# Products of constants and zeros ahead of twenty waits of TensorE, in an eight-core decoder layer

**Profile.** The page is one execution under the profiler, slowest core; times in us unless marked ns, Lnnn a source line. Parts: engine busy times, 40 slices in busy tenths (PEclk is TensorE's granted clock), DMA queues, the critical chain, the costliest instruction groups (busy, mean ns, idle before and its releaser), DMA issues.

```text
span 2878.2 us, 57110 instructions; the slowest of 8 cores (2840.0 to 2878.2 us)
## 1 busy us (share of the span) xinstructions
PE 2099.0 (73%) x19157; PEld 1727.6 (60%) x19157; DVE 1644.3 (57%) x3378; ACT 1333.2 (46%) x3162; POOL 158.6 (6%) x297
## 2 busy tenths in 40 slices
PE   3765555667677888768877697767876787788777
PEld 2544444555466667656766576656764676667666
DVE  1424554746346665776567665666566656665632
ACT  1444564356332663356435554356335633764231
POOL 1100000000000000000001001000001000000000
PEclk8877675789888999889988998889987998899888
DMA  9896898298875635683668455763667355735544
GB/s 184 199 227 147 199 201 215 96 208 186 154 207 188 210 111 178 221 264 111 198 216 258 153 181 198 242 226 107 207 220 250 131 176 199 260 111 195 190 137 171
DMA packets 147657, 541.91 MB, mean 188 GB/s; under 512 B 19200, under 2 KB 21456, under 8 KB 146496
## 3 DMA queue, kind: packets, MB, share of 16 engines
q1 hardware_dynamic: 117648, 412.06, 43.3%
q0 software_dynamic: 29728, 126.19, 20.7%
HBM read 541.78 MB, written 75.83 MB: 215 GB/s over the span
## 4 chain that ended last, share of the span: by engine, by line
PE 43%; DVE 19%; DMA 16%; issue 10%; ACT 9%; DVEq 1%; SPq 0%; POOL 0%; ACTq 0%; POOLq 0%
PE PS L445 20%; DMA wslot<-scr 6%; PE PS L454 6%; PE PS L2122 5%; DMA WA_p<-cmv 3%; DVE tmpA_p L1354 2%; DMA wslot<-w_in 2%; DMA scr<-wslot 2%; DMA XF_p<-sgdn 2%; DVE hnT_p L429 1%; PE PS L853 1%; PE PS L1620 1%; PE PS L1621 1%; DVE WA_p L1690 1%; DMA mkp<-OG_p 1%
## 5 line engine op out<-in xcount | busy, mean ns | idle before, releaser
L445 PE MATMUL PS<-hnT_p,wslot 128*128 128x256 bf16 x7424 | 950.3, 289 | 217.6 <-DVE hnT_p L429 67.0
L445 PEld LDWEIGHTS PS<-hnT_p,wslot 128*128 128x128 bf16 x7424 | 750.8, 103 | 361.8 <-issue 242.9
L1354 DVE SCALAR_TENSOR_TENSOR tmpA_p<-CIN_p,CF,tmpA_p 128x256 f32<-128x256 f32 x576 | 272.6, 483 | 185.4 <-ACT CIN_p L1291 143.0
L2122 PE MATMUL PS<-wslot,FA_p 128*128 128x256 bf16 x1408 | 180.1, 289 | 53.0 <-DVE FA_p L2231 38.6
L2231 DVE TENSOR_TENSOR FA_p<-tmpA_p,PS 128x256 bf16<-128x256 f32 x176 | 73.8, 419 | 204.5 <-PE PS L445 124.7
L2122 PEld LDWEIGHTS PS<-wslot,FA_p 128*128 128x128 bf16 x1408 | 142.1, 103 | 79.1 <-issue 56.4
L1620 PE MATMUL PS<-WA_p,WB_p 128*128 128x128 bf16 (+1 forms) x512 | 104.9, 262 | 63.5 <-ACT WA_p L1724 22.2
L454 PE MATMUL PS<-wslot,FA_p 128*128 128x256 bf16 x1024 | 136.1, 289 | 9.7 <-issue 5.3
L2176 ACT ACTIVATE tmpA_p<-PS 128x256 f32<-128x256 f32 x176 | 67.5, 383 | 159.9 <-PE PS L445 159.7
L454 PEld LDWEIGHTS PS<-wslot,FA_p 128*128 128x128 bf16 x1024 | 103.6, 104 | 36.8 <-issue 20.9
L1731 ACT ACTIVATE N_p<-PS 128x512 bf16<-128x512 f32 x96 | 57.1, 595 | 136.2 <-PE PS L1635 97.2
(11 more groups left out here) (436 smaller groups left out, 4358.7 us busy)
## 6 DMA issues: line engine op xcount, KB each, us to landing
wslot<-scr SPq DMA_DIRECT2D x652, 512.0 KB, 4.9
wslot<-w_in POOLq DMA_DIRECT2D x36, 512.0 KB, 15.2
scr<-wslot SPq DMA_DIRECT2D x36, 512.0 KB, 12.1
XF_p<-cmk POOLq DMA_DIRECT2D x32, 512.0 KB, 6.8
wslot<-scr SPq DMA_DIRECT2D x32, 384.0 KB, 5.9
ORX_p<-xp POOLq DMA_DIRECT2D x8, 1024.0 KB, 6.8
XF_p<-xp POOLq DMA_DIRECT2D x8, 1024.0 KB, 6.2
yp<-XF_p POOLq DMA_DIRECT2D x8, 1024.0 KB, 5.0
```

The lines of the kernel that those rows point to most:

```text
L445: ins = E.e.matmul(pb(b, ntok), lhsT=wv(t, k, ncols, j * 128, 128), rhs=src[:, k * ntok:(k + 1) * ntok], start=(k == 0), stop=(k == nk - 1))
L1354: E.e.scalar_tensor_tensor(out=CACC[r][:], in0=CIN[cc % 8][:, i:i + TB], scalar=cw[:, i * 24 + cc:i * 24 + cc + 1], in1=CACC[r][:], op0=AL ...
L2122: ins = E.e.matmul(pb(b, WC)[0:P.tw, :], lhsT=P.FA[:, kk * P.tb + tau * P.tw: kk * P.tb + (tau + 1) * P.tw], rhs=wv(tiles[g][1], k, WC, 0, ...
```

**Starting point.**

- time, median of 3: 2886.67 us
- profiled execution: its slowest core's span (also its time): 2878.2 us
- spans of the 8 cores: 2840.0 to 2878.2 us
- mean granted TensorE clock, core 0: 0.861
- TensorE matmul busy: 2099.0 us (73%), 19157 instructions
- VectorE, ScalarE busy: 1644.3 us (57%), 1333.2 us (46%)
- chain that ended last: PE 43%, DVE 19%, DMA 16%, issue 10%, ACT 9%

**Task.**

```python
h = rmsnorm(x, norm_mix_g)
rq, rk, rv, rg, qkv, z, bb, aa, ga, gb = split(h @ w_in)
o_r, s_ret = retention_chunked(rotary(rq), rotary(rk), rv, s_ret)       # 4 heads
y_a = (silu(rg) * groupnorm(o_r)) @ w_branch_a
gq, gk, gv = split(silu(causal_conv(qkv, conv_buf)))
o_g, s_gdn = gated_delta_chunked(l2norm(gq), l2norm(gk), gv, beta, g, s_gdn)   # 8 heads, a triangular solve per chunk
y_b = (rmsnorm(o_g) * silu(z)) @ w_branch_b
x = x + (sigmoid(ga) * y_a + sigmoid(gb) * y_b) @ w_out
x = x + cross_attn(rmsnorm(x), mk, mv, w_xq, w_xo)                      # 4 heads, 256 memory tokens
x = x + (silu(rmsnorm(x) @ w_gate) * (rmsnorm(x) @ w_up)) @ w_down
y = rmsnorm(x)
```

**Modification.** A helper issues n matmuls of 512 columns, of a block of ones and a tile of zeros, into the bank that the next `take` will give. They start when that bank is free. The helper is called ahead of twenty waits, with 2 to 16 products: 104 products for each of the 8 blocks, 16 for each of the 16 samples in `smix`, and 9 for each sample in `pe_soutput`, 1232 in all. Nothing reads what they write.

```diff
+    def peek(self):
+        b = self.ring
+        while b == self.spare:
+            b = (b + 1) % 8
+        if b in self.held:
+            self.wait_ge(*self.held[b])
+        return b
+        still = sbt("still", [128, 512])
+        def pe_warm(E, n):
+            b = E.peek()
+            for _ in range(n):
+                E.e.matmul(pb(b), lhsT=ones_b[:], rhs=still[:], start=True, stop=True)
 # pe_smix, each sample
+                    pe_warm(E, 10)
                     E.wait_ge("s_srb", b); E.wait_ge("s_fm", "qTr")
+                    pe_warm(E, 6)
                     E.wait_ge("s_sgb", b); E.wait_ge("s_l2", "q")
 # pe_soutput, each sample
+            pe_warm(E, 9)
             E.wait_ge("s_pm", b // 4); E.wait_ge("s_vcb", (b, 3))
 # pe_proj, pe_small, pe_setup, pe_rn
+            pe_warm(E, 8)
             E.wait_ge("norm_T", ((blk, "in"), NT - 1))
+            pe_warm(E, 5)
             E.wait_ge("sm_g", blk)
+            pe_warm(E, 2 if tau else 8)
             E.wait_ge("su_g2", key)
+                if hf == 0:
+                    pe_warm(E, 8)
                 E.wait_ge("qsq", (blk, hf)); E.wait_ge("rn_sq", (blk, hf))
 # pe_chain, pe_rec
+                    if tau == 0 and g == 0:
+                        pe_warm(E, 6)
                     E.wait_ge("wa", (key, 1)); E.wait_ge("wb", (key, 1))
+                    if tau == NT - 1:
+                        pe_warm(E, 12 if g else 2)
                     E.wait_ge("lv_a", (key, 3)); E.wait_ge("lv_b", (key, 3)); E.wait_ge("mo", (key, 2))
+            if tau == NT - 1 and g == 0:
+                pe_warm(E, 3)
             E.wait_ge("ttf", key); E.wait_ge("rtl", key)
 # pe_xattn, pe_branches, pe_post
+                if h % 2 == 0:
+                    pe_warm(E, h + 2)
                 b = E.take(("xd", key), 1, "xr", key)
+                        if h0 == 0:
+                            pe_warm(E, 9)
                         E.wait_ge("rn_o", (blk, 1))
+            pe_warm(E, 7)
             E.wait_ge("norm_T", ((blk, "x"), P.nt - 1))
+            pe_warm(E, 12)
             E.wait_ge("norm_T", ((blk, "f"), P.nt - 1))
+            pe_warm(E, 16)
             E.wait_ge("ff", (blk, "ff", 21))
```

More of the change, by code:

```diff
@@ L1063, in dve_consts @@
             E.e.tensor_scalar(out=onesq_b[:], in0=ones_f[:], scalar1=1.0 / 256, scalar2=None, op0=ALU.mult).then_inc(*K.to("setup_dve", 1))
-            for t in (SR, SRb, SG, SGb):
+            for t in (SR, SRb, SG, SGb, still):
                 E.e.memset(t[:], 0.0).then_inc(*K.to("setup_dve", t.name))
```

**Predicted.** It took TensorE, busy three quarters of the block below its full clock, to carry the largest part of the chain. Gains of 62 us over eight blocks and 5 us early, less small overruns, gave 2887 - 65 = 2822 us, range 2760 to 2880.

**Effect.** The edit saved 1.3% of the run time.

The changed kernel took 2851.68 us (median of four runs, 2844.03 to 2984.68) against 2885.61 us for the kernel before (also of four). The ratio is 0.9869 with a 95% interval of 0.9839 to 0.9900: about 38 us less, 29 to 46 by the interval. Timed again on another chip the ratio was 0.9851 (0.9812 to 0.9890). The medians also hold slower runs, in which the clock of one die or of both was lower; the ratios leave these out, so read the ratios.

The account below looks back on a forecast made before the run.

Parts of the forecast that it names:

- The forecast's likeliest case: Whole kernel: 2822 us, from 2887 us less 65 us; faster by over 2% had chance 0.55.
- some 22 us of a block are products running slow: TensorE in one block: 29 us of clock missing over 72 us, engine busy 78% of it, so some 22 us.
- Half of that recovered, 11 us: Per block: added products stand at about half of the clock's falls, some fail to hold the level; 50% taken, 11 us.
- 70% of it reaches the end: Per block: 70% of the 11 us shortens the kernel, since VectorE, ScalarE and DMA end other waits; 8 us.
- An added product takes 0.19 us: Each added product of 512 columns: about 0.19 us at the upper level, twice the 0.096 us of 256 columns.
- Overruns of "a few us in all": At the waits: 12 products fill 2.3 us, 16 fill 3.1 us, inside mean waits of 3.2 and 5.5 us; small overruns.
- 62 us "for eight blocks": Over all eight blocks: the gain of 8 us per block comes to 62 us.
- Five us from the first block, with the samples: First 500 us, with the samples: mostly bound by transfers and state updates, so only 5 us gained.
- The forecast way to slower: A third of the 1232 products, 234 us in all, overrun with no clock won back: about 2960 us; chance 0.06.

**Why the time fell, and why by 38 us and not by 65.**

**The cause.** Products that nothing reads, issued into waits of TensorE, keep its granted clock at the 2.4 GHz level, so that the products behind the wait run at full rate. Cut to one column each, with everything else kept, they gave a ratio of 0.9995 (0.9970 to 1.0019) and a clock of 0.86, where the full ones gave 0.9869 and 0.93. Within that interval the clock is the whole of the gain. By the Trainium skill, "TensorE: Matmul & The Clock Gate", Part 1, "the default state is throttled, and activity releases the throttle"; the 22 products behind one wait, 4.85 us after an idle 5.46 us and 2.56 us after a filled wait, agree.

**The direction and the mechanism** were forecast: fewer products at the lower level, no wait shortened. The forecast's likeliest case, 2822 us, faster by over 2% (chance 0.55), was too large: 65 us against some 38, a change within 2% (chance 0.39). The time, 2852 us, lay in the range of 2760 to 2880. Step by step:

- *"some 22 us of a block are products running slow"*, worked out as missing clock times busy share. Laid over the products themselves, the missing clock was 25.2 us per middle block (median of the cores). Sound.
- *Half of that recovered, 11 us.* Too low: 6.5 us of 25.2 were left, so 18.7 us, three quarters, were recovered.
- *70% of it reaches the end.* Too high: the gain and the overruns at the two places ahead of v products together make 6.3 + 2.6 + 0.4 = 9.3 us per block, half of 18.7 us. TensorE got faster and met other releasers sooner, whose times did not change. Ahead of the last block's branch products, for instance, the gap between the kernel's own products grew from 2.0 to 3.4 us, though the 9 added products fill only 1.9 us of it. It is luck that the two errors nearly cancel: 9.3 us against 7.7 us forecast.
- *An added product takes 0.19 us.* Too low: it was worked out as twice the mean of a stretch whose 52 products are not all of 256 columns. One of 512 columns took 0.216 us, so 12 take 2.6 us and not 2.3, and all 1232 take 266 us and not 234.
- *Overruns of "a few us in all"*: the step that failed. It looked at two long waits only. The 12 products ahead of the v products of the second group have no wait behind them: before the change the product ahead was still running in seven of the eight blocks, and the idle time in the other was 0.2 us. The place lost 2.59 us in every middle block, and 2 products ahead of the first group's v products lost another 0.43 us, some 24 us over eight blocks. With the 12 left out the gain per middle block went from 6.5 to 8.4 us and, in a second pair of profiles, from 6.4 to 8.5 us; the kernel was timed at a ratio of 0.9797 (0.9746 to 0.9848) beside 0.9851 (0.9812 to 0.9890) for the whole change, intervals that overlap, though each of its three lowest times is below each of the other's. In the last block, where nothing is interleaved, two more places overran: 16 products in a wait of 1.05 us cost 2.1 us, and 12 products in a wait of 2.32 us took 5.1 us at the lower level, which the faster products behind them gave back only in part (net 1.0 to 1.3 us). With those two groups and 9 more products dropped too, the last stretch took 3.6 us less than in the changed kernel, and 1.7 and 3.0 us less than in two profiles of the kernel that lacks the first 12 only.
- *62 us "for eight blocks"*: 6.3 us held for the four middle blocks alone. The stretch of nearly three blocks before them gained 12 us, and the tail lost 2.
- *Five us from the first block, with the samples*: it ended 5 us later in the median of the cores, though its missing clock fell from 148 to 94 us. TensorE waits there for state transfers and updates (18.3 us in three waits for one of the transfers, core 0, before). With the samples' products left out the ratio was 0.9843 (0.9807 to 0.9880), no different. Whether they cost a few us is open.

**The mean clock overstates the win.** On core 0 the clock missing over the span fell from 400 to 206 us, and the span by 35 us. Of the 400 us, 263 lay on products and the rest on idle time, where it costs nothing. The Trainium skill, "TensorE: Matmul & The Clock Gate", Terms, puts the penalty at the throttled time x (1 - K/N); that would be 400 us here. In this case it is an upper bound: half of it was removed, and a fifth of that half came out as time.

**The forecast way to slower**, the lower level or early arrivals making a third of the 1232 products overrun with nothing won, did not come about as a whole, but it is what happened at the 12 products.

**What to carry to other kernels.**

Keep TensorE busy through waits that are long and have dense products behind them, and size each filler by the wait at that very place in each block, the last one too: a wait of 5.46 us took 16 products of 512 columns and paid 2.7 us, and the same 16 in a wait of 1.05 us cost 2.1 us. Before adding filler at a place, read the idle time directly ahead of the instruction there; where there was none, 12 products cost 2.6 us and leaving them out won back some 2 us of that. Issue filler while the upper level still holds: 12 products that came after it had fallen took 5.1 us in place of 2.6. When a place shows a loss, take its filler out before calling it an overrun: 9 products at a place that lost 1.4 us had not overrun, and without them the work behind took 1.4 us more. Do not value the clock by its mean: count the time of products at the lower level. Here about half of what was recovered of it came out as time, as other engines ended the waits.

**What the runs showed of the hardware.**

Filler of ones times zeros holds the upper level, in the rows above, while 16 products of one column, 0.54 us in all, leave it to fall. A product of 512 columns took 2.59 us / 12 = 0.216 us from start to start at the upper level, and at the lower (granted clock 0.50, in the last block) 4.70 us / 11 = 0.427 us.

In four of the eight profiles a third level turned up, 0.81, on cores 4 to 7 only, for 19 to 60 us per core in three of them and 432 to 460 us in the one with the last block's products dropped (445 us on core 7). Its last stretches, by the columns of the windows above:

```profile
2790.00:2800.00 10.00, 10.00 (x130) 8.58 (x128) 2.37 (x8) 2.26 (x9) 0.00 (x0) 0.81 0.64 215
2800.00:2868.00 68.00, 49.16 (x446) 38.83 (x444) 12.44 (x29) 8.72 (x23) 1.79 (x3) 0.74 0.42 140
```

The Trainium skill, "TensorE: Matmul & The Clock Gate", Part 1, tells of a peak-current limiter that takes a whole die to 13/16 of the clock (0.81) while three or more of its cores run dense products. The level agrees. Its extent does not: here it came to pairs of cores, 4 with 5 and 6 with 7, at different times, mostly for 4 to 8 us at a time (up to 151 us in the profile with 445 us), and in the profiles of the kernel before and of the changed one no record of it is found. That is why the last stretch of the kernel with the last block's products dropped is read on cores 0 to 3.
